# Where the heads' stage waits for its stores: end of the stage, or the places of use

### Which function is being tuned?

```python
def mixer_layer(x, c, ...):
    h = rmsnorm(x, norm_pre) * (1.0 + scale) + shift
    hA, cA, bA, zA, qkv, zB, beta_raw, alpha_raw, gA, gB = split(h @ w_in)
    yA = ((bA * causal_dwconv(cA * hA, conv_a_w)) * silu(zA)) @ w_out_a
    q, k, v = split(silu(causal_dwconv(qkv, conv_b_w)))      # 8 heads of 128
    o, S = gated_delta_chunked(l2norm(q), l2norm(k), v, beta, g, s0)
    yB = (rmsnorm(o, onorm_w) * silu(zB)) @ w_out_b
    merged = sigmoid(gA) * yA + sigmoid(gB) * yB
    y = x + gate * rmsnorm(merged @ w_o, norm_post)
    return y, new_buf_a, new_buf_b, S
```

### What was edited?

SyncE no longer waits for the stage's stores at the end of the heads' stage. Its waits for the stores of xbs, za and S_s stand ahead of the load of block 1 in the tail; those for S_p and the copies of the tails of the convolution states stand at the end of the tail. VectorE waits for the stores of xbs ahead of its first operation in the tail. No instruction of any other engine is changed.

```diff
@@ heads' stage, block.sync
                         sp.dma_start(out=S_p_d[h], in_=S).then_inc(s_S, 16)
-                sp.wait_ge(s_S, 16 * NH)
-                for i in range(2):
-                    sp.wait_ge(s_xo[i], 16 * NH * 2)
-                    sp.wait_ge(s_za[i], 16 * 16)
-                sp.wait_ge(s_tq, 32)
-                sp.wait_ge(s_so, 16 * NH)
@@ tail, block.sync
                     sp.dma_start(out=XB[nb % 2], in_=xbs_d[nb]).then_inc(s_bl[nb % 2], 16)
+                for i in range(2):
+                    sp.wait_ge(s_xo[i], 16 * NH * 2)
+                    sp.wait_ge(s_za[i], 16 * 16)
+                sp.wait_ge(s_so, 16 * NH)
                 block_in(1)
...
                 sp.wait_ge(s_tail, 64)
+                sp.wait_ge(s_tq, 32)
+                sp.wait_ge(s_S, 16 * NH)
@@ tail, block.vector
             def _(dve):
+
+                for i in range(2):
+                    dve.wait_ge(s_xo[i], 16 * NH * 2)
                 for kind, u, nb, fo in TAIL:
```

### What did one profiled run look like?

One profiled execution on the slowest core, in us unless ns is written; L12 is line 12 of the kernel. 1 busy time (PEld: TensorE's weight loads), 2 busy tenths in 40 slices (PEclk: granted clock), 3 DMA queues, 4 the chain that ended last, 5 costly groups with the idle time before them and its releaser, 6 DMA issues. The chain is left out here.

```text
span 1388.9 us, 29001 instructions; the slowest of 8 cores (1376.9 to 1388.9 us)
## 1 busy us (share of the span) xinstructions
PE 1146.3 (83%) x9032; PEld 627.1 (45%) x9032; DVE 777.7 (56%) x1376; ACT 795.9 (57%) x1600; POOL 485.7 (35%) x766
## 2 busy tenths in 40 slices
PE   1457888888878978979988898899970899999996
PEld 1333354544444544545555545555550354444442
DVE  0273667847848668676685767968540112333334
ACT  1641767868868778777667566757640113333332
POOL 2323243433333434617355546645350110111110
PEclk9968999999989979989999899989775898999999
DMA  9944222022003103122404131222299811131114
GB/s 163 287 94 76 46 38 45 13 39 45 5 16 50 28 19 50 32 73 41 99 9 106 21 85 33 71 50 49 70 145 177 201 38 46 60 122 62 61 57 151
DMA packets 58915, 99.80 MB, mean 72 GB/s; under 512 B 12792, under 2 KB 38936, under 8 KB 55184
## 3 DMA queue, kind: packets, MB, share of 16 engines
q0 software_dynamic: 9456, 33.97, 16.5%
q1 hardware_dynamic: 49312, 63.98, 15.3%
HBM read 105.24 MB, written 27.11 MB: 95 GB/s over the span
## 5 line engine op out<-in xcount | busy, mean ns | idle before, releaser
L1294 PE MATMUL ps_B<-sb_hT,sb_wt 128*128 128x512 bf16 x1024 | 274.6, 399 | 16.1 <-PEq L525 6.1
L1356 PE MATMUL ps_B<-sb_hT,sb_arena 128*128 128x512 bf16 x1024 | 271.5, 391 | 14.8 <-ACT sb_arena L1530 5.8
L63 ACT ACT_TABLE_LOAD x162 | 207.8, 1283 | 79.9 <-PE ps_B L1857 33.6
L1650 DVE SCALAR_TENSOR_TENSOR sb_arena<-sb_arena,sb_vecs 128x1024 f32<-128x1024 f32 x144 | 204.8, 1423 | 29.9 <-POOL sb_arena L1109 26.5
L1857 PE MATMUL ps_B<-sb_hT,sb_arena 128*128 128x512 bf16 (+1 forms) x640 | 127.6, 343 | 36.3 <-PEq L1011 31.6
L1600 ACT ACTIVATE sb_arena<-ps_B 128x256 bf16<-128x256 f32 x224 | 87.5, 396 | 108.1 <-PE ps_B L1403 107.0
L1294 PEld LDWEIGHTS ps_B<-sb_hT,sb_wt 128*128 128x128 bf16 x1024 | 92.6, 101 | 111.7 <-issue 38.9
L1912 DVE TENSOR_TENSOR sb_arena<-ps_B,sb_arena 128x512 f32<-128x512 f32 (+1 forms) x66 | 44.8, 678 | 164.2 <-PE ps_B L1857 125.7
L1356 PEld LDWEIGHTS ps_B<-sb_hT,sb_arena 128*128 128x128 bf16 x1024 | 89.5, 99 | 97.3 <-issue 28.3
L1889 ACT ACTIVATE sb_arena<-ps_B 128x512 bf16<-128x512 f32 (+1 forms) x66 | 38.8, 588 | 129.7 <-PE ps_B L1857 129.6
L1708 DVE CAST_PREDICATED sb_arena<-sb_mkb,ps_B 128x256 bf16<-128x256 uint16 x160 | 69.0, 432 | 65.4 <-PE ps_B L1413 64.5
(11 more groups left out here) (278 smaller groups left out, 2270.0 us busy)
## 6 DMA issues: line engine op xcount, KB each, us to landing
sb_arena<-xp SPq DMA_DIRECT2D x8, 1024.0 KB, 21.7
sb_wt<-w_head POOLq DMA_DIRECT2D x8, 1024.0 KB, 11.4
sb_arena<-w_bra POOLq DMA_DIRECT2D x32, 256.0 KB, 5.6
S_s<-sb_arena SPq DMA_DIRECT2D x8, 1024.0 KB, 5.7
sb_arena<-xp SPq DMA_DIRECT2D x16, 512.0 KB, 4.2
y_p<-sb_arena SPq DMA_DIRECT2D x16, 512.0 KB, 2.9
sb_wt<-ada_w POOLq DMA_DIRECT2D x4, 1024.0 KB, 13.8
za_scratch<-sb_arena SPq DMA_DIRECT2D x32, 128.0 KB, 2.9
```

What stands on the lines that cost most here:

```text
L63: self.act.preload_act_table_set(self.SETS[name])
L1294: ins = pe.matmul(out=B[0][:, :], lhsT=wt[:, k, j * 128:(j + 1) * 128], rhs=hT[:, k, t0:t0 + 512], start=(k == 0), stop=(k == 7))
L1356: ins = pe.matmul(out=B[1][:, :], lhsT=wA[:, j, k, :], rhs=hT[:, k, t0:t0 + 512], start=(k == 0), stop=(k == 7))
L1650: d_c[j].up(dve.scalar_tensor_tensor(out=acc, in0=pres[j][:, t:t + HW], scalar=vecs[:, V_CB + t * 24 + ch:V_CB + t * 24 + ch + 1], in1=acc ...
```

### How long did it take before?

| | |
|---|---|
| time, median of 3 runs | 1390.72 us (1389.24 to 1393.03) |
| the profiled execution: its own time, span of its slowest core (core 4) | 1390.53 us, 1388.9 us |
| spans of the eight cores | 1376.9 to 1388.9 us |
| TensorE (PE) busy on core 4 | 1146.3 us, 83% of the span |
| SyncE's wait L1048 for the S_p store | 11.6 us |
| waits of L1049 to L1052 behind it | 0.2 us |
| last computing instruction of the heads' stage (GpSimd, L1268) | 1052.13 to 1053.39 us |
| TensorE's wait at the barrier, core 4; the other cores | 31.6 us; 23.5 to 30.0 us |
| granted TensorE clock, 1053 to 1085 us; from 1088 us | 0.50 (1.2 GHz); 1.00 (2.4 GHz) |

### What happened to the run time?

The kernel needs nearly the same time, 0.24% more.

The changed kernel took 1394.3 us (median), the kernel before 1390.8 us in the same rounds; ratio 1.0024, 95% interval 1.0015 to 1.0033. That is 2.1 to 4.6 us slower. The profiled execution after took 1391.56 us, its slowest core (core 5) 1389.9 us; the eight cores lie between 1380.3 and 1389.9 us.

A forecast was written before the change was run, and what follows sets the result against it. Transfers were taken to bound the kernel around the change. The second product 3 us later plus 1.4 us at half clock made about 4 us on one core, put at +2.5 us overall: 1393 us, range 1387 to 1399.

The forecast's parts named there:

- The path is transfers: Around the stage's end: transfers, not an engine, bind the kernel; SyncE waits 11.6 us there for the S_p store.
- the 3.3 us of the tail's first product: Start of the tail: ga needs only hT and the gate weights, so its 3.3 us move into idle time.
- TensorE gains about 3 us at most: Tail's second product: at most 4.5 us sooner, less 1.4 to 1.6 us for the new start at half clock.
- The strongest way to the other side: At the handover: w_o's packets start too late to hinder xb, second product starts at 1080.8, kernel takes 1387.6 us.
- w_o delays block 0 by 7 us: Block 0's xb load: lands at 1088, taken between 1084 (even sharing) and 1094 (w_o first); second product 3 us later.
- the one that the estimate leaned on: Shares where GpSimd's queue last met SyncE's: GpSimd's took 88.7%, SyncE's got 14.6%.
- The second start at half clock: Tail's second product: starts after a new idle stretch and at half clock, costing 1.4 to 1.6 us.
- Cores with a shorter wait at the barrier lose less: Other cores at the stage's end: should lose less than this core's about 4 us, so +2.5 us on the time.
- The sum forecast: Whole kernel: +2.5 us on the time, after about 4 us on the core it was worked out for.

### Why was the prediction right, and which of its terms were not?

The main cause of the slowdown is that the stage's end had also held back GpSimd. Let go with the others, it issues the 2 MB of w_o some 9 us sooner (3.9 us behind block 0's load instead of 12.5, in the mean core), into the transfers that the handover waits for, though no one reads w_o for a long time yet (on one core of the kernel before it was issued at 1082.2 us and first read at 1159.0). With GpSimd alone made to wait for the xbs stores again, and all else of the change kept, the kernel took 1388.2 us, 0.9977 of the kernel before (0.9963 to 0.9990); with GpSimd free and TensorE held back instead, 1403.0 us (1.0087, 1.0070 to 1.0104). So in the changed kernel w_o's early start costs 6.5 us (1.0024 less 0.9977, of 1390.7 us), and the early release of the other engines alone is worth a gain of 3.2 us. The 12 us are what w_o would cost if TensorE still waited for the stores.

- *The path is transfers, and the 3.3 us of the tail's first product (a gate, ga, which needs no loaded block) move into idle time.* Right. It starts 3.6 us behind the issue of block 0's load instead of 12.3.
- *TensorE gains about 3 us at most, if w_o does no harm.* Right: 3.2 us with w_o held back (0.0023 of 1390.7); in the rows the second product starts 4.5 us sooner, and half clock takes 1.1 us of that back. The strongest way to the other side, 1387.6 us, is thus what happens once w_o's collision is taken away.
- *w_o delays block 0 by 7 us (1088 instead of 1080.8), so the second product starts 3 us later.* The load is late, but by less, and the second product is not late at all. The load landed 15.5 us after its issue, 11.1 before: 4.4 us. That just ate what the early first product had brought: the second starts at 15.6 us in both kernels. What the estimate missed is when w_o's transfers begin. They moved nothing for 4.2 to 5.4 us after their issue, and by then 191 to 221 of block 0's 256 large packets had started. Where the two did meet, the split was not far from the one that the estimate leaned on (88.7% of the engines' time for GpSimd's queue, 14.6% for SyncE's): 74.1 and 27.0% on core 4. So the other side's condition, that w_o's packets start too late to hinder block 0, was partly met. The prediction also puts w_o into the queue that moves za, xbs and the stores; it has GpSimd's own queue, and only the transfer engines are shared.
- *The second start at half clock (1.2 GHz, not 2.4) costs 1.4 to 1.6 us.* Right, a little low: 1.8 us, from 9.2 us between the second products of units 0 and 1 with VectorE's wait taken away, against 7.4 before. With TensorE also kept at work through the pause, the distance was 7.4 us again.
- *Not named: VectorE's own wait for the xbs stores.* The last of these small stores was issued ahead of w_o and landed behind it, 23.0 us after issue instead of 10.4. With buffers that need no such wait, the distance between the second products fell from 10.0 to 9.2 us: 0.8 us.
- *Cores with a shorter wait at the barrier lose less.* Wrong, it is the other way in the two profiled executions. Up to unit 8 the three cores with 29.5 to 31.6 us of wait lost 0.7 to 1.2 us, the five with 23.5 to 26.5 us lost 2.4 to 5.0. After the change block 0 lands 15.3 to 16.0 us after issue on every core; the five on which it had landed in 9.1 to 11.5 us had more to lose than those with 12.0 to 13.0.

The sum forecast, +2.5 us, stands beside +2.6 us in the mean core and +3.5 us in the medians. That it came so close is luck. The start of the second product was put 3.0 us too late; against that, half clock was put 0.4 us too low, VectorE's 0.8 us were missing, and 1.9 us (from 3 and 1.4 down to 2.5) had been taken off for the other cores, most of which lost more. On core 4, for which it was worked out, the forecast was 4 us and 1.2 us came.

The Trainium skill, page "DMA: Bandwidth & Descriptors", section "Queues, rings and completion order", says that a transfer engine takes turns between its queues packet by packet. The traces here agree, if a packet of the profile is taken for one of the page's: while both queues had work, GpSimd's moved 118 packets and SyncE's 153, and once block 0 had landed 170 and 200, these with 1.13 MB against 0.15 MB. With them 128 KB in small packets landed only 0.2 us behind the 2 MB of w_o. No run changed the size of the packets, so it is not shown that this is the reason.

### What carries over to other kernels?

A wait at a stage's end holds back more than the work it is written for: before it is moved, list what every engine will issue the moment it is free, and ask which queue that goes into. Here one wait kept on the engine that fetched weights not needed for another 75 us turned a 0.24% loss into a 0.23% gain. And an engine released early into a short piece of work followed by a new wait pays for a second cold start, so the piece that moves is worth less than it seems: here 1.1 of 4.5 us went back to half clock.

### What did the runs show of the hardware?

- TensorE's clock rose while the engine stood idle and fell while it worked. With GpSimd held back, core 4 shows a granted clock of 0.50 (1.2 GHz) during the first product, 0.95 on average in the pause of 3.18 us behind it, and 0.61 during the next product, whose eight matmuls took 3.03 us. With extra matmuls in the pause (another core) the clock was 1.00 (2.4 GHz) through them and through the next product, which took 1.90 us.
- GpSimd's loads of w_o moved their first packet 4.2 to 5.4 us after their issue, on eight of eight cores, in the kernel before and in the changed one.
- Order of issue is not order of landing across queues: a store of 128 KB, issued 2 to 3 us ahead of 2 MB from the other queue, landed behind all of it on eight of eight cores.
- Thirty-four more matmuls in TensorE's stream removed a pause of 2.0 to 4.7 us some 60 us later, in the sample block's unit, on six of eight cores (0.6 and 0.9 us were left on two), and the rest of the kernel was 2.8 us shorter. The pause stands behind the unit's 191st recorded matmul without extra matmuls (the 190th where TensorE had only the extra wait for the stores), behind the 173rd with 18 (1.2 to 2.5 us) and behind the 157th with 34, each time as many earlier as were added. So it keeps its place in the instruction stream, not in the data; what it is was not tried.
